# Router logits with the split router weights as stationary operand, in a one-layer conv, attention and mixture-of-experts block

## The diff under test

The router weights' high and low parts are put side by side as one 128x72 stationary operand per k. The turned tile moves, 128 columns at a time. A `score` is 16 matmuls: eight with all 72 weight columns against the high data, eight with the 36 high columns against the low data, into 72 partitions of 128 tokens. VectorE copies these 72x128 sums to SBUF, and one more matmul, of plain fp32, with the copy as weights and a 72x36 matrix of two stacked identities moving, adds the two parts and turns them back to 128x36. This `add_parts` stands after the `route` that follows each `score`; the bias is added after it. GpSimd builds the 72x36 matrix at the start of the stage.

```diff
-    wr_hi = mem.at("rs_wrhi", base, [P, KT, NR], F32R)
-    wr_lo = mem.at("rs_wrlo", base + 1152, [P, KT, NR], F32R)
+    wr_both = mem.at("rs_wrboth", base, [P, KT, 2 * NR], F32R)
+    by_part = mem.at("rs_bypart", base + 4096, [2 * NR, P])
+    fold = mem.at("rs_fold", base + 9536, [2 * NR, NR])
+    wr_hi, wr_lo = wr_both[:, :, 0:NR], wr_both[:, :, NR:2 * NR]
...
         def _(pool):
+            pool.memset(fold[:], 0.0).then_inc(fold_done, 1)
+            for part in range(2):
+                pool.wait_ge(fold_done, part + 1)
+                pool.affine_select(out=fold[:], in_=fold[:], compare_op=ALU.not_equal, fill=1.0,
+                                   base=-part * NR, pattern=[[-1, NR]], channel_multiplier=1).then_inc(fold_done, 1)
...
             def add_bias(t):
                 dve.wait_ge(logits_mm, t + 1)
-                dve.tensor_tensor(logits[:, t, :], pl[:, 0:NR], br[:], ALU.add).then_inc(logits_done, 1)
+                dve.tensor_copy(by_part[:], pl[0:2 * NR, 0:P]).then_inc(by_part_done, 1)
+                dve.wait_ge(folded, t + 1)
+                dve.tensor_tensor(logits[:, t, :], pl[:, P:P + NR], br[:], ALU.add).then_inc(logits_done, 1)
...
             def score(t):
+
                 pe.wait_ge(tlo_done, t + 1)
+                if t == 0:
+                    pe.wait_ge(wrlo_done, 1)
+                both, high = pl[0:2 * NR, 0:P], pl[0:NR, 0:P]
+                pe.matmul(both, wr_both[:, 0, :], t_hi[:, 0, :], start=True, stop=False)
+                pe.matmul(high, wr_hi[:, 0, :], t_lo[:, 0, :], start=False, stop=False)
+                for k in range(1, KT):
+                    pe.matmul(high, wr_hi[:, k, :], t_lo[:, k, :], start=False, stop=False)
+                    last = pe.matmul(both, wr_both[:, k, :], t_hi[:, k, :], start=False, stop=(k == KT - 1))
+                last.then_inc(logits_mm, 1)
+
+            def add_parts(t):
+
+                pe.wait_ge(by_part_done, t + 1)
                 if t:
                     pe.wait_ge(logits_done, t)
                 else:
-                    pe.wait_ge(wrlo_done, 1)
-                for k in range(KT):
-                    last = split3(pe, pl[:, 0:NR], t_hi[:, k, :], t_lo[:, k, :], wr_hi[:, k, :], wr_lo[:, k, :],
-                                  k == 0, k == KT - 1)
-                last.then_inc(logits_mm, 1)
+                    pe.wait_ge(fold_done, 3)
+                pe.matmul(pl[:, P:P + NR], by_part[:], fold[:], start=True, stop=True).then_inc(folded, 1)
...
             score(0)
             route(1)
+            add_parts(0)
             product((3,), second)
             score(1)
             route(2)
+            add_parts(1)
             for t in range(4, NB):
                 product((t,), first)
                 score(t - 2)
                 route(t - 1)
+                add_parts(t - 2)
                 product((t,), second)
             score(NB - 2)
             route(NB - 1)
+            add_parts(NB - 2)
             score(NB - 1)
+            add_parts(NB - 1)
```

More of the change, by code:

```diff
@@ L1210, in residual @@
     names = ("consts_in", "whi", "wlo", "y_done", "x2_done", "squared", "rms", "recip", "xn_done",
-             "turned", "t_hi", "t_lo", "logits_mm", "logits_done", "xn_stored", "wr_hi", "wr_lo")
+             "turned", "t_hi", "t_lo", "logits_mm", "logits_done", "xn_stored", "wr_hi", "wr_lo",
+             "by_part", "folded", "fold")
     (consts_in, whi, wlo, y_done, x2_done, squared, rms, recip, xn_done,
-     turned, thi_done, tlo_done, logits_mm, logits_done, xn_stored, wrhi_done, wrlo_done) = (
+     turned, thi_done, tlo_done, logits_mm, logits_done, xn_stored, wrhi_done, wrlo_done,
+     by_part_done, folded, fold_done) = (
         sem("rs_" + n) for n in names)
@@ L1254, in _ @@
             act.wait_ge(wlo, KT)
-            act.activation(wr_hi[:], wr[:], ACT.Copy).then_inc(wrhi_done, 1)
+            act.activation(wr_hi, wr[:], ACT.Copy).then_inc(wrhi_done, 1)
             def front(t):
@@ L1286, in _ @@
             dve.wait_ge(wrhi_done, 1)
-            dve.tensor_tensor(wr_lo[:], wr[:], f32(wr_hi[:]), ALU.subtract).then_inc(wrlo_done, 1)
+            dve.tensor_tensor(wr_lo, wr[:], f32(wr_hi), ALU.subtract).then_inc(wrlo_done, 1)
             def front(t):
```

## The program it belongs to

```python
y = (sigmoid(ga) * y_a + sigmoid(gb) * y_b) @ w_merge_out[l]
h = h + y                                   # (1, 1040, 1024), 1024 rows go on
# hierarchical_moe(rms_norm(h, norm2_g[l]), ...)
g_logits = (xf @ w_rg + b_rg).astype(jnp.float32)        # 1024 -> 4 groups
g_idx = jnp.argmax(g_logits, axis=-1)
e_logits = (xf @ w_re + b_re).astype(jnp.float32).reshape(N, N_GROUPS, EXPERTS_PER_GROUP)
e_logits = jnp.take_along_axis(e_logits, g_idx[:, None, None], axis=1)[:, 0]
top_p, top_j = lax.top_k(jax.nn.softmax(e_logits, axis=-1), TOP_K_IN_GROUP)
```

## The kernel as it stood

| what | value |
|---|---|
| median of 3 runs | 2136.44 us |
| profiled execution, own time | 2143.18 us |
| its span | 2141.6 us |
| PE busy over the span | 2000.8 us (93%) |
| PE weight loads (PEld) | 1616.8 us (75%) |
| DVE / ACT busy | 1080.5 / 886.5 us |
| mean granted TensorE clock | 0.963 |
| stage of `residual`, window 1400 to 1460 us | PE busy 60.00 of 60 us |
| window 1460 to 1470 us | PE busy 5.37 of 10 us, clock 0.67 |
| window 1470 to 1476 us | PE busy 5.30 of 6 us, clock 0.50 |

### Profiler output for the unedited kernel

The page is one execution under the profiler, slowest core; times in us unless marked ns, Lnnn a source line. Parts: engine busy times, 40 slices in busy tenths (PEclk is TensorE's granted clock), DMA queues, the critical chain, the costliest instruction groups (busy, mean ns, idle before and its releaser), DMA issues. The chain is left out here.

```text
span 2141.6 us, 26675 instructions
## 1 busy us (share of the span) xinstructions
PE 2000.8 (93%) x9580; PEld 1616.8 (75%) x9580; DVE 1080.5 (50%) x1158; ACT 886.5 (41%) x1013; POOL 214.5 (10%) x231
## 2 busy tenths in 40 slices
PE   6999999999989999999999999895299999999995
PEld 5999988888868777766666677784288888888884
DVE  5322231111135442046666644434298888888883
ACT  5211122222134333224444431311287777777783
POOL 0000000000000000000000000001422222222231
PEclk9999999999999999989999999996599999999998
DMA  5743426444116646123223134321599999999995
GB/s 135 73 48 43 51 44 61 87 72 102 51 49 158 158 119 150 32 61 91 78 75 92 31 128 166 141 89 60 182 386 384 381 381 380 381 383 383 380 386 193
DMA packets 132000, 355.74 MB, mean 166 GB/s; under 512 B 16801, under 2 KB 75218, under 8 KB 107298
## 3 DMA queue, kind: packets, MB, share of 16 engines
q1 hardware_dynamic: 114530, 301.47, 45.8%
q0 software_dynamic: 17408, 53.44, 9.3%
HBM read 305.78 MB, written 53.29 MB: 168 GB/s over the span
## 5 line engine op out<-in xcount | busy, mean ns | idle before, releaser
L1809 DVE TENSOR_TENSOR ex_wlo<-ex_raw,ex_whi 128x2048 fp32r<-128x2048 f32 x192 | 433.7, 2286 | 88.0 <-ACT ex_whi L1745 87.8
L1745 ACT ACTIVATE ex_whi<-ex_raw 128x2048 fp32r<-128x2048 f32 x190 | 363.3, 1915 | 147.1 <-DMA ex_raw<-in_w_exp_gate_dram 71.3
L332 PE MATMUL cm_o<-h_hi,cm_wlo 128*128 128x342 f32 (+1 forms) x768 | 203.7, 360 | 4.9 <-DVE c_lo L514 4.2
L332 PE MATMUL cm_o<-h_lo,cm_whi 128*128 128x342 f32 (+1 forms) x768 | 201.6, 357 | 0.0
L332 PE MATMUL cm_o<-h_hi,cm_whi 128*128 128x342 f32 (+1 forms) x768 | 200.8, 356 | 0.0
L1076 PE MATMUL at_o<-at_pt,vx 128*128 128x512 f32 (+4 forms) x448 | 180.5, 484 | 0.0
L907 ACT ACTIVATE at_pt<-at_st 128x512 f32<-128x512 f32 (+4 forms) x224 | 101.0, 451 | 190.7 <-PE at_st L1062 149.8
L794 PE MATMUL qk_mm<-qk_wlo,h_hi 128*128 128x512 f32 (+1 forms) x416 | 167.7, 403 | 9.0 <-DVE qk_wlo L677 9.0
L322 DVE TENSOR_TENSOR cm_wlo<-cm_raw,cm_whi 128x1024 fp32r<-128x1024 f32 x48 | 58.6, 1222 | 216.9 <-ACT cm_whi L318 215.9
L795 PE MATMUL qk_mm<-qk_whi,h_lo 128*128 128x512 f32 (+1 forms) x416 | 165.4, 398 | 0.0
L796 PE MATMUL qk_mm<-qk_whi,h_hi 128*128 128x512 f32 (+1 forms) x416 | 164.5, 395 | 0.0
(11 more groups left out here) (276 smaller groups left out, 3658.6 us busy)
## 6 DMA issues: line engine op xcount, KB each, us to landing
ex_raw<-in_w_exp_gate_dram SPq DMA_DIRECT2D x64, 1024.0 KB, 23.4
ex_raw<-in_w_exp_up_dram SPq DMA_DIRECT2D x64, 1024.0 KB, 22.8
ex_raw<-in_w_exp_down_dram SPq DMA_DIRECT2D x64, 1024.0 KB, 22.6
cm_raw<-in_w_in_dram SPq DMA_DIRECT2D x40, 512.0 KB, 8.3
qk_raw<-in_w_in_dram SPq DMA_DIRECT2D x12, 1024.0 KB, 8.7
at_ka<-ka_scratch SPq DMA_DIRECT2D x32, 260.0 KB
qa_scratch<-qk_t POOLq DMA_DIRECT2D x8, 1024.0 KB, 13.1
at_qa<-qa_scratch SPq DMA_DIRECT2D x16, 512.0 KB
```

The lines of the kernel that those rows point to most:

```text
L332: last = pe.matmul(out, w[s][:, k, :], y[:, k, c], start=(k == 0 and step == 0), stop=(k == KT - 1 and step == 2))
L1745: act.activation(w_hi[2 * unit + s][:], raw[par][2 * unit + s][:], ACT.Copy).then_inc(whi, 1)
L1809: dve.tensor_tensor(w_lo[par][2 * unit + s][:], raw[par][2 * unit + s][:], f32(high[:]), ALU.subtract).then_inc(wlo, 1)
```

## Forecast, written ahead of the run

TensorE was taken to bound the residual stage. Terms of -6.2 - 2.4 + 2.5 + 2.5 summed to -3.6 us, of which 3 us were taken off, giving 2133.5 us, range 2128.5 to 2139.

## Measured

New time over old: 0.9957, so close to no change.

| | before | changed |
|---|---|---|
| median of 8 runs each | 2137.39 us | 2128.65 us |
| ratio, 95% interval | | 0.9957 [0.9943, 0.9971] |
| profiled execution, own time | 2143.18 us | 2130.83 us |
| its span | 2141.6 us | 2129.3 us |

The kernel became faster by 0.43%, some 9 us. The two traces differ by 12.3 us of span, but 2.6 us of that lie ahead of the change: VectorE begins to add `x` to tile 2 at 1378.93 us in the kernel before and at 1376.33 in the changed one. From there to the last tile's bias the distance shrinks by 10.1 us, and behind it nothing is given back (665.9 us to the end of the span before, 666.4 after).

The account below looks back on a forecast made before the run.

Parts of the forecast that it names:

- The step that failed: Residual stage, 1400 to 1460 us: TensorE is never idle, so a score's cost, 2.60 us for 24 matmuls, counts in full.
- Shorter scores: Scores of tiles 0 and 2 to 5: 1.55 us saved, about 0.3 given back, 1.25 us gained each, -6.2 us.
- the folding matmul: The added matmul behind each score's passes: gives back about 0.3 us of the 1.55 us saved.
- Price of a pass: Score passes with loads of 72 and 36 columns: estimated at 0.065 us each, 1.05 us a score.
- That 128 moving columns cost no more than 36: Score passes: 128x128 weights set the 0.11 us price, so 128 moving columns should cost no more.
- Last score: End of the stage: 5.40 us wait becomes about 2.1 us, plus about 0.9 for copy and fold: -2.4 us.
- A new wait: Before product 4: TensorE idles some 3.5 us for VectorE's copy behind tile 3's norm; product 4 starts later, +2.5 us.
- Slow matmuls behind that wait: After TensorE's new idle time: matmuls at half clock, allowed +2.5 us.
- The way to the end of the kernel: From the stage through routing to the experts: of the summed -3.6 us, 3 us are taken off the kernel's time.

Follow-up runs that it names:

- The second traces: The kernel before and the changed kernel, each run once more without an edit: 2141.76 us (single time) and 2127.58 us (median of 6).

## Review

### Why the prediction had the direction right and the size wrong

The forecast was 3 us less, to 2133.5 us; measured were 8.7 us less by the medians, 9.2 by the ratio of 0.9957. The time ended just inside the lower bound of the range, and the outcome that came, faster by more than 0.3%, had been given a chance of only 0.14.

**The main cause of the gain is twofold: the scores became shorter, and they stopped lowering TensorE's clock.** A score takes 1.00 us instead of 2.60; over the stage that is worth 7.0 us, and 2.2 us more in the last score, less 3.9 us for a new wait. The rest, some 4 us, is the clock. In two traces of the kernel before, the granted clock fell to 0.50 (1.2 GHz of 2.4) five times behind the scores of tiles 0 to 5, always within about a microsecond behind the 24 passes of 36 columns and with TensorE busy throughout. Each fall lasts about 3.4 us and costs about 1.6. With nothing altered in the scores but the width of the passes, 108 columns instead of 36 at the same 0.11 us each, the falls were gone and the kernel took 0.9981 [0.9972, 0.9990] of its time, 4.1 us less. The changed kernel moves 128 columns in each pass, and in both its traces none of these scores is followed by a fall.

**The step that failed** is the first one: that TensorE is never idle there, so a score's own length counts in full. TensorE is indeed never idle there, but this took the score's cost to be its 24 passes alone, and put what the score does to the clock at nothing. The matmuls that follow a score at half clock belong to its price as well. They could have been read ahead of the run: with TensorE busy 20.00 us of 20, the kernel before was granted 0.91 from 1400 to 1420 us and again from 1440 to 1460, and 1.00 from 1420 to 1440. This term was missing, 4.1 us by the kernel with widened passes.

The other terms, one by one:

- Shorter scores, forecast at 1.25 us for each of five: measured 1.40. The additions of `x` to two tiles that follow each other stand 14.44 us apart before where the clock doesn't fall, and 13.04 after. A score takes 1.00 us instead of 2.60, and the folding matmul, which adds the two parts of the sums, 0.14 instead of the 0.3 that was allowed. Together -7.0 us for -6.2.
- Price of a pass, forecast at 0.065 us from the length of the weight loads: measured 0.0625. The loads last 0.19 us for 128 columns, 0.14 for 72 and 0.11 for 36. That the load sets the new price is not shown: passes begin 0.06 to 0.07 us apart whether a load of 72 or of 36 columns stands between them. The Trainium skill, "TensorE: Matmul & The Clock Gate", section "LDWEIGHTS (loading the stationary operand)", says that a load is priced by its columns and not by its rows. The trace agrees: a load of 72 rows and 128 columns lasts 0.19 us, as one of 128 rows does, and fewer columns take less. But there is a fixed part on top: (192 - 99) / 112 = 0.83 ns a column between loads of 128 and of 16 columns, and 99 ns for 16.
- That 128 moving columns cost no more than 36 beside a 128-column load was read from a 144-column matmul that stood 0.11 us ahead of the next load. That row doesn't give the price of a pass, as the next matmul there began 0.17 us later. The conclusion holds by the widened passes, 108 columns at 0.11 us.
- Last score, forecast at -2.4 us: -2.2.
- A new wait. VectorE norms tile 3 before it copies tile 1's sums, and TensorE now needs that copy before product 4. Forecast at 3.5 us of idle time: 3.49. Product 4 began 5.79 us behind the start of tile 1's score instead of 3.45: +2.3 us, for +2.5.
- Slow matmuls behind that wait, forecast at +2.5 us: +1.6. Only some 3.4 us ran at half clock. The forecast had set a duration of 1.97 us for eight turnings beside a distance between two starts of 0.85 us; duration against duration it is 1.97 to 1.10. With TensorE made to need the copy later, so that it no longer waits, the stretch between the additions of `x` to tiles 3 and 4 shrank from 20.57 to 15.21 us. These 5.4 us are near the 3.49 + 1.6 of both.
- The way to the end of the kernel, for which 0.6 us were taken off: 0.4 (665.9 us from the last bias to the end before, 666.4 after).

Without the clock of the kernel before, the terms of the stage give -7.0 + 2.3 - 2.2 + 1.6 = -5.3 us. That is what the traces show between the kernel with widened passes and the changed one: 104.5 and 99.2 us from tile 0's addition of `x` to the last bias, 5.3 less. With the 4.1 us of the clock it makes 9.4, against 8.7 to 9.2 measured. The second traces agree: from tile 2's addition of `x` to the last bias the first pair of traces differs by 10.1 us, with three falls before, and the second pair by 8.5 us (95.06 and 86.59), with two.

The same page of the Trainium skill, section "HAM oscillation — how this bites in real kernels", ties a falling clock to gaps in which TensorE waits. The trace agrees for the changed kernel, where the one fall between the first score and the last product came a microsecond behind 3.49 us of idle time. It doesn't for the kernel before, whose falls came with TensorE busy 4.00 us of 4.

Not shown: whether the shorter score alone, with narrow columns, would also have kept the clock up. The widened kernel only shows that more columns at the same length did it. Nor is it shown why some scores of 36 columns were followed by a fall and others not.

### What to carry to other kernels

A burst of matmuls with few moving columns can cost twice: by its passes, and by the half clock of what follows, even where TensorE never idles; look at the granted clock of the stretch behind it. Where 128-column loads set the price of a pass, as here at 0.11 us for 36 and for 108 moving columns, try the narrow side as the stationary one. And when a result gains a second hop over VectorE, look in both engines' orders for the place where something long stands in front of it.

### What the runs showed of the hardware that was not expected

- TensorE's clock fell behind 24 passes of 36 columns (2.6 us) with no idle time, behind some of the scores of tiles 0 to 5 and not behind others: three in one trace, two in another. In both traces it also fell while the last matmuls of tile 6's score ran. It didn't fall behind 24 passes of 108 columns, nor behind 16 of 128, of the same tiles.
- Moving 108 columns instead of 36 against 128-column weights cost nothing: 0.11 us a pass either way.
